# Weighted expert sum of three token tiles moved from VectorE to TensorE

## The chip, the cores and the metric

The kernel is one program on one core of a Trainium2 chip. Its time is the device time in microseconds (us). Engines are named TensorE (PE; PEld for its weight loads), VectorE (DVE), ScalarE (ACT), GpSimd (POOL) and SyncE (SP, which issues most DMAs).

## The reference

One inference step of a two-layer decoder: 512 prompt tokens and 32 sample tokens, 1024 channels, float32. Each layer has a mixer and then a mixture of experts: a router picks for every token one group of experts and in it two experts, and gives each a weight. What the change touches is the last line, the sum over a token's two experts, and the residual add and norm behind it:

```
e_val, e_idx = lax.top_k(jax.nn.softmax(el_sel, axis=-1), TOP_K_IN_GROUP)
e_w = e_val / jnp.sum(e_val, axis=-1, keepdims=True) * g_val
...
act = jax.nn.silu(hg) * hu * combine[..., None].astype(x.dtype)
y = jnp.einsum('mef,efd->md', act, w_down)
...
x = x + hier_moe(rms_norm(x, p['g_ffn'][layer]), ...)     # then rms_norm of the next mixer, or g_final
```

## The kernel before

Tokens stand in five tiles, 0 to 3 of 128 rows and 4 of 32 rows (`ROWS`), in the residual `X` (128 partitions x 5 x 1024). Every matmul is float32. After the router, the program runs 32 experts one after the other with their weights streamed from memory (`experts(n)` on every engine, n = 0 or 1 for the layer). Each expert's outputs are scattered by GpSimd (L631) into a table in DRAM, so that in the end every token has its two expert rows side by side there.

Then comes the combine stage, once per layer. SP fetches the two rows of a token, tile by tile, into `yg[i]` (L497), in the order 0 to 4. `combine(n)` on VectorE (L1179 to 1192) then does two instructions per tile at L1187: X += first row x its weight, X += second row x its weight, with the weights as per-partition scalars in `cw`. The second waits for the first by a semaphore.

In layer 0 the stage goes on as the norm of the next mixer, call 2 of `norm`. ScalarE squares a tile and sums it (L719), takes the root (L721), VectorE the reciprocal (L974), ScalarE scales the tile (L725), TensorE turns it in eight 128x128 transposes (`turn`, L1536) and VectorE moves them out of PSUM with the gain (L981). On VectorE the update of tile s+1 stands ahead of the reciprocal of tile s (L972 to 974), and the transposes of tile s-1 are moved out after that. TensorE takes the tiles in turn; after each `turn(2, i)` stand three matmuls of 128x384 on constants whose result nobody reads (`stay_warm(3, 6)`, L1544, into PSUM bank 6). The transposes use banks 0 to 3. Behind them comes the first projection of the convolution module (L1969).

In layer 1 the stage is the end of the program: update, root and reciprocal as before, then VectorE scales the tile into the output (L1511), and SP stores it. TensorE has nothing to do there.

A float32 matmul against float32 data shows as two matmul records in the trace (two passes); a transpose shows as one.

Of the kernel before, what the change touches and what calls it, by code (L numbers as in the profile page):

```python
# [25 lines left out]
ALU = mybir.AluOpType  # L26
# [3 lines left out]
P = 128  # L30
D = 1024
# [5 lines left out]
TILES = 5  # L37
# [12 lines left out]
SLOTS = 4  # L50
MSLOTS = SLOTS + 2
PIECE = 1024
CK = 31
PE_CONV = (1, 4, 6, 7)
DVE_CONV = tuple(c for c in range(KD) if c not in PE_CONV)
# [2 lines left out]
ODD_ORDER = (4, 2, 3, 0, 1)  # L58
# [75 lines left out]
def program(nc, x_in, w_mix0, kv_in, w_out, w_pw1, w_pw2, w_moe, smalls, consts, masks, rows, st_a, st_c,  # L134
            y_out, k_out, v_out, ua_p_out, ua_s_out, uc_p_out, uc_s_out):
    ctx = ExitStack()
    with ctx:
# [3 lines left out]
        def sem(name):  # L141
            return ctx.enter_context(nc.semaphore(name))
# [34 lines left out]
            return ap.to_broadcast(shape)  # L177


        x_in_done = [sem(f"x_in_done_{i}") for i in range(TILES)]  # L180
        consts_in = sem("consts_in")
        masks_in = sem("masks_in")
        masks_made = sem("masks_made")
        smalls_in = sem("smalls_in")
        dense_w = [sem(f"dense_w{c}") for c in range(4)]
        later_w = [sem(f"later_w{c}") for c in range(3)]
        wout_w = sem("wout_w")
        state_a_in = sem("state_a_in")
        state_c_in = sem("state_c_in")
        row_in = sem("row_in")  # L190

        outs_done = sem("outs_done")
# [65 lines left out]
        class Moe:  # L258

            def __init__(self):  # L260
                self.logits = sem("logits")
                self.gshift = sem("gshift")
                self.gexp = sem("gexp")
                self.eshift = sem("eshift")
                self.eexp = sem("eexp")
                self.picks = sem("picks")
                self.ranks = sem("ranks")

                self.places = sem("places")
                self.table = sem("table")  # L270
                self.tokens = sem("tokens")
                self.jobs = sem("jobs")
                self.xn_out = sem("xn_out")
                self.ix_ready = sem("ix_ready")
                self.iy_ready = sem("iy_ready")
                self.rows_clear = sem("rows_clear")
                self.seen = sem("seen")
                self.rows_in = [sem(f"rows_in_{v}") for v in range(3)]
                self.rows_turned = sem("rows_turned")
                self.rows_kept = sem("rows_kept")  # L280
                self.w_in = [sem(f"w_in_{u}") for u in range(MSLOTS)]
                self.gu_done = sem("gu_done")
                self.sg_ready = sem("sg_ready")
                self.act_ready = sem("act_ready")
                self.at_done = sem("at_done")
                self.at_kept = sem("at_kept")
                self.down_done = sem("down_done")
                self.y_kept = sem("y_kept")
                self.y_out = [sem(f"y_out_{b}") for b in range(3)]
                self.fetched = [sem(f"fetched_{i}") for i in range(TILES)]  # L290
                self.all_out = sem("all_out")
                self.combined = sem("combined")

        class Further:

# [85 lines left out]

        def wait_residual(eng, call, s, i):
            if call == 0:
                eng.wait_ge(x_in_done[i], 16)
            elif call % 2:
                eng.wait_ge(x_half, 10 * (call // 2) + 2 * s + 2)
            else:
                eng.wait_ge(x_updated, TILES * (call // 2 - 1) + s + 1)
# [6 lines left out]
        def turn_bank(call, s, h):  # L395

            return 6 + h if call % 2 else (2 * s + h) % 4

        def diags(n):

# [32 lines left out]
        def _(sp):  # L433
# [1 line left out]
            sp.dma_start(sv[:, :], smalls).then_inc(smalls_in, 16)  # L435

            for i in range(3):
                sp.wait_ge(x_in_done[i], 16)
            sp.dma_start(ring[:, 0, :], w_mix0[0]).then_inc(dense_w[0], 16)
            sp.dma_start(view(A_YT, 4 * P), masks).then_inc(masks_in, 16)  # L440
            sp.dma_start(ring[:, 1, :], w_mix0[1]).then_inc(dense_w[1], 16)
            sp.dma_start(ring[:, 2, :], w_mix0[2]).then_inc(dense_w[2], 16)

# [4 lines left out]
                sp.wait_ge(proj_done, m)  # L448
                sp.dma_start(ring[:, c, 0:n], kv_in[c, :, 0:n]).then_inc(later_w[c], 16)
            sp.wait_ge(proj_done, 23)  # L450
            sp.dma_start(ring[:, 3, 0:4096], w_out).then_inc(wout_w, 16)

            def experts(n):
                for u in (2, 0, 1, 3) if n == 0 else (0, 1, 2, 3):
# [37 lines left out]
            def fetch(n):  # L492

                sp.wait_ge(moe.all_out, n + 1)
                for i in range(TILES):
                    src = ys_dram.rearrange("(t q) c -> t (q c)", q=4)[P * i:P * i + ROWS[i], :]
                    sp.dma_start(yg[i][0:ROWS[i], :], src).then_inc(moe.fetched[i], 16)  # L497

            experts(0)

            for c in range(4):

                if c == 2:
                    fetch(0)
                    sp.wait_ge(moe.fetched[TILES - 2], 16)
                sp.wait_ge(moe.down_done, EXPERTS - MSLOTS + (PW1_SLOT[c] - EXPERTS) % MSLOTS + 1)
                sp.dma_start(ring[:, PW1_SLOT[c], 0:4096], w_pw1[c]).then_inc(dense_w[c], 16)
            sp.wait_ge(hT_ready, 30)
            sp.dma_start(cs[:, :, :, :], st_c).then_inc(state_c_in, 16)
            for c in range(2):  # L510
                sp.wait_ge(z_done, 4 * (c + 1))
                sp.dma_start(ring[:, PW1_SLOT[c], 0:4096], w_pw2[c]).then_inc(later_w[c], 16)
# [13 lines left out]
        def _(pool):  # L526
# [34 lines left out]
            def experts(n):  # L561
# [94 lines left out]
                body(4, False)  # L656
                body(5, False, EXPERTS % MSLOTS)

            experts(0)

            pool.wait_ge(hT_ready, 30)
            nc.gpsimd.memset(cu[:, :, 0:CK - 1], 0.0).then_inc(pool_link, 1)
# [21 lines left out]
            for k in range(KD):  # L684
                pool.wait_ge(centred, KD + k + 1)
                nc.gpsimd.tensor_tensor(sq[:, k, lo:hi], cT[:, k, lo:hi], cT[:, k, lo:hi], ALU.mult
                                        ).then_inc(squared_late, 1)
            experts(1)


        @block.scalar
        def _(act):
            for i in range(TILES):
                act.dma_start(X[0:ROWS[i], i, :], x_in[P * i:P * i + ROWS[i], :]).then_inc(x_in_done[i], 16)
            links = [0]

            def link(ins):
# [242 lines left out]
        def _(dve):  # L940
# [103 lines left out]
                places()  # L1044


            dve.wait_ge(masks_in, 16)
            nc.vector.tensor_copy(mb[:, 0:P], ident).then_inc(masks_made, 1)
            nc.vector.tensor_copy(mb[:, P:5 * P], view(A_YT, 4 * P)).then_inc(masks_made, 1)
            dve.wait_ge(masks_made, 2)  # L1050
# [128 lines left out]
            def combine(n):  # L1179

                def update(i):
                    r = ROWS[i]
                    dve.wait_ge(moe.fetched[i], 16 * (n + 1))
                    for k in range(2):
                        if k:
                            dve.wait_ge(moe.combined, TILES * n + i + 1)
                        nc.vector.scalar_tensor_tensor(out=X[0:r, i, :], in0=yg[i][0:r, D * k:D * k + D],  # L1187
                                                       scalar=cw[0:r, ODD_ORDER.index(i), k:k + 1],
                                                       in1=X[0:r, i, :],
                                                       op0=ALU.mult, op1=ALU.add  # L1190
                                                       ).then_inc(x_updated if k else moe.combined, 1)
                return update

            def routing(n):
# [236 lines left out]
            def glu(c):  # L1431
# [4 lines left out]
                dve.wait_ge(sig_ready, c + 1)  # L1436
                if c == 0:
                    dve.wait_ge(pool_link, 4)
                    dve.wait_ge(state_c_in, 16)
                s = sigm[:, c % 2, :]  # L1440
                link(nc.vector.scalar_tensor_tensor(out=cu[:, c, CK - 1:CK - 1 + HALF], in0=psum[:, b, 0:HALF],
                                                    scalar=ba, in1=s[:, 0:HALF], op0=ALU.add, op1=ALU.mult))
# [74 lines left out]
        def _(pe):  # L1517
# [251 lines left out]
                           start=k == 0, stop=k == KD - 1)  # L1769
                t.then_inc(moe.logits, 1)  # L1770

            pe.wait_ge(wout_w, 16)
            pe.wait_ge(ya_made, 2)
            pe.wait_ge(so_kept, 8)
            pe.wait_ge(o_kept, 2)
# [137 lines left out]

            experts(0)

            for i in range(TILES):
                turn(2, i)
                stay_warm(3, 6)
            pe.wait_ge(hT_ready, 30)
            hT2 = hT_of(2)  # L1920

# [72 lines left out]
            for c in range(2):  # L1994
                pe.wait_ge(later_w[c], 32)
            project(3, cT, KD, lambda k, h: ring[:, PW1_SLOT[h], 512 * k:512 * k + 512], pw2_done,
                    lambda: variance(1))
            experts(1)


def constants():
# [128 lines left out]
```

## Time and profile before

| | us |
|---|---|
| median of three timed runs (lowest, highest) | 1230.31 (1228.34, 1233.59) |
| profiled execution: its own time | 1223.12 |
| profiled execution: span, first to last instruction | 1221.4 |
| TensorE busy in the span | 1054.9 (86%) |
| VectorE busy | 393.9 (32%) |
| ScalarE busy | 212.2 (17%) |
| GpSimd busy | 182.8 (15%) |
| mean granted TensorE clock | 0.948 of full speed |

The span is what the trace covers; the time of the execution is 1.7 us longer. TensorE's busy time is an upper view of it, since matmuls overlap in it. The rows below come from the page of the profile and from the trace of that one execution. Times in them count from the start of the span. A clock of 1.00 is 2.4 GHz, 0.50 is 1.2 GHz. In a timeline, a bracket tells how long the engine was idle before a row and what released it.

### The profile page before, as it was taken

The numbers are of one execution on the slowest core, as the hardware profiler recorded it, in microseconds if no ns is written. First come the engines' busy times: TensorE is split into PE (matmuls) and PEld (weight loads), VectorE is DVE, ScalarE is ACT, GpSimd is POOL, SyncE is SP. The second block draws the span as 40 slices with busy tenths as digits, with TensorE's granted clock in tenths as the row PEclk, the third lists the DMA queues.
The fourth block names the chain that finished last, engine by engine and source line by source line (L and its number), as shares of the span: only waits on it lengthen the run. The fifth ranks groups of instructions, "written<-read, shape, count | busy, mean of one in ns | idle before, by whom it ended". The sixth has DMA issues, their size and how long they took to land.

```text
span 1221.4 us, 18833 instructions
## 1 busy us (share of the span) xinstructions
PE 1054.9 (86%) x7047; PEld 669.2 (55%) x7048; DVE 393.9 (32%) x850; ACT 212.2 (17%) x421; POOL 182.8 (15%) x280
## 2 busy tenths in 40 slices
PE   5999999869899987788399999989969988798890
PEld 4888786554555443344177767644545545454440
DVE  2000002455622111111339899454452111111116
ACT  4010011323301110110230101162110101011112
POOL 1000010000043221211103121110022222232120
PEclk9999999989999989999799999989998999999995
DMA  9422132340579999999641100250087999889835
GB/s 359 179 97 105 47 120 71 114 197 22 229 265 409 408 409 407 406 404 409 278 175 70 69 2 1 60 207 22 35 344 296 407 408 399 347 343 408 327 142 224
DMA packets 72608, 281.58 MB, mean 231 GB/s; under 512 B 11791, under 2 KB 12367, under 8 KB 69265
## 3 DMA queue, kind: packets, MB, share of 16 engines
q1 hardware_dynamic: 55824, 251.51, 52.4%
q0 software_dynamic: 10960, 17.89, 4.1%
q10 hardware_dynamic: 5744, 11.10, 2.8%
q8 instruction: 53, 0.87, 0.3%
q14 instruction: 27, 0.21, 0.0%
HBM read 270.21 MB, written 29.65 MB: 246 GB/s over the span
## 4 chain that ended last, share of the span: by engine, by line
PE 56%; DMA 25%; DVE 12%; ACT 4%; issue 2%; DVEq 0%; ACTq 0%; SPq 0%; POOLq 0%; POOL 0%
DMA ring<-w_moe 15%; PE psum L1606 11%; PE psum L1838 9%; DMA ar<-w_moe 7%; PE psum L1748 5%; PE psum L1969 5%; DVE ar L1459 4%; PE psum L1893 4%; PE psum L1932 3%; PE psum L1601 2%; PE psum L1866 2%; PE psum L1821 1%; PE psum L1768 1%; DVE ar L1225 1%; PE psum L1599 1%
## 5 line engine op out<-in xcount | busy, mean ns | idle before, releaser
L1838 PE MATMUL psum<-ring,ar 128*64 128x256 f32 x1408 | 179.2, 400 | 22.7 <-DMA ring<-w_moe 20.8
L1838 PEld LDWEIGHTS psum<-ring,ar 128*64 128x64 f32 x1408 | 101.8, 143 | 96.3 <-issue 28.2
L1606 PE MATMUL psum<-ar,ring 128*128 128x272 f32 x576 | 132.7, 393 | 0.0
L1969 PE MATMUL psum<-ar,ring 128*128 128x272 f32 x512 | 120.8, 398 | 3.0 <-DVE ar L1445 3.0
L1606 PEld LDWEIGHTS psum<-ar,ring 128*128 128x128 f32 x576 | 109.3, 190 | 22.9 <-issue 0.3
L1969 PEld LDWEIGHTS psum<-ar,ring 128*128 128x128 f32 x512 | 97.9, 192 | 27.9 <-issue 4.2
L1459 DVE SCALAR_TENSOR_TENSOR ar<-ar,sv 128x512 f32<-128x512 f32 x120 | 107.0, 893 | 5.8 <-ACT ar L895 1.9
L1388 DVE COPY ar<-psum 128x128 f32<-128x128 f32 x64 | 18.7, 291 | 265.3 <-PE psum L1883 262.5
L1838 PE MATMUL psum<-ar 128*64 128x256 f32 x640 | 81.8, 400 | 14.9 <-DMA ar<-w_moe 14.9
L1748 PE MATMUL psum<-ring,ar 128*128 128x512 f32 x192 | 87.9, 606 | 0.0
L1893 PE MATMUL psum<-ring,ar 128*64 128x512 f32 x352 | 84.1, 598 | 0.8 <-DVE ar L1388 0.8
L1838 PEld LDWEIGHTS psum<-ar 128*64 128x64 f32 x640 | 45.7, 143 | 50.1 <-DMA ar<-w_moe 17.9
L631 POOL DMA_INDIRECT expert_outputs<-ar,ixy x64 | 63.8, 997 | 55.4 <-POOL ixy L628 55.4
L818 ACT ACTIVATE ar<-psum 128x128 f32<-128x128 f32 x64 | 17.8, 278 | 301.6 <-PE psum L1838 301.6
L827 ACT ACTIVATE ar<-psum 128x512 f32<-128x512 f32 x64 | 38.2, 597 | 127.4 <-PE psum L1893 127.4
L1748 PEld LDWEIGHTS psum<-ring,ar 128*128 128x128 f32 x192 | 35.7, 193 | 39.0 <-issue 38.8
L1059 DVE TENSOR_TENSOR ar<-psum,ar 128x272 f32<-128x272 f32 x2 | 0.9, 442 | 160.8 <-PE psum L1606 160.8
L1370 DVE TENSOR_TENSOR ar<-psum,sv 128x512 f32<-128x512 f32 x64 | 41.2, 685 | 32.2 <-PE psum L1821 32.2
L1381 DVE TENSOR_TENSOR ar<-ar,psum 128x128 f32<-128x128 f32 x64 | 18.4, 288 | 102.2 <-ACT ar L818 102.2
L1544 PE MATMUL psum<-cst 128*128 128x384 f32 x122 | 46.1, 522 | 0.0
L1821 PE MATMUL psum<-cst,ar 128*128 128x128 f32 x256 | 37.9, 292 | 7.6 <-DMA ar<-normed_rows,mb 7.6
L1821 PEld LDWEIGHTS psum<-cst,ar 128*128 128x128 f32 x256 | 31.6, 194 | 20.4 <-issue 11.5
(238 smaller groups left out, 1076.0 us busy)
## 6 DMA issues: line engine op xcount, KB each, us to landing
ring<-w_moe SPq DMA_DIRECT2D x44, 3072.0 KB, 16.8
ar<-w_moe SPq DMA_DIRECT2D x20, 3072.0 KB, 16.7
ring<-w_mix SPq DMA_DIRECT2D x4, 3072.0 KB, 20.7
ring<-w_pw SPq DMA_DIRECT2D x6, 2048.0 KB, 11.3
ring<-expert_outputs SPq DMA_DIRECT2D x8, 1024.0 KB, 8.0
ring<-kv_in SPq DMA_DIRECT2D x2, 2880.0 KB, 11.6
normed_rows<-ar ACTq DMA_DIRECT2D x8, 512.0 KB, 2.6
X<-x_in ACTq DMA_DIRECT2D x4, 512.0 KB, 9.5
```

The lines of the kernel that those rows point to most:

```text
L631: pool.indirect_dma_start(ys_dram, bass.IndirectOffsetOnAxis(ixy[:, b:b + 1], 0), yj[b], None, bounds_check=4 * TOK - 1, oob_is_err=False) ...
L827: nc.scalar.activation(yj[b], psum[:, 4 + u % 2, :], ACT.Copy).then_inc(moe.y_kept, 1)
L1370: nc.vector.tensor_tensor(xt[:, 4 * h:4 * h + 4, :], psum[:, 3 + 4 * h, :].rearrange("p (k t) -> p k t", k=4), bcast(g[:, :, None], [P, 4, ...
L1459: t = nc.vector.scalar_tensor_tensor(out=out, in0=src, scalar=w, in1=out, op0=ALU.mult, op1=ALU.add)
L1544: mm(psum[:, bank, 0:C_SM], ident, cst[:, 0:C_SM], start=True, stop=True)
L1606: t = mm(psum[:, b + h, 0:HALF], w[:, k, P * c:P * c + P], hT[:, k, HALF * h:HALF * h + HALF], start=k == 0, stop=k == KD - 1)
L1748: t = mm(psum[0:r, b + h, :], src[:, k, P * i:P * i + r], weights(k, h), start=k == 0, stop=k == blocks - 1)
L1821: t = tr(psum[:, 3 + 4 * (k // 4), o:o + P], rows_[:, k, :], ident)
L1838: t = mm(psum[64 * f:64 * f + 64, u % 2, 0:2 * P], xt[:, k, 64 * (u % 2):64 * (u % 2) + 64], w[:, k, f, :], start=k == 0, stop=k == KD - 1)
L1893: t = mm(psum[64 * h:64 * h + 64, 4 + u % 2, :], aT[:, 64 * k:64 * k + 64], slot(u % MSLOTS)[:, o:o + 512], start=k == 0, stop=k == 1)
L1932: t = mm(psum[32 * s:32 * s + 32, 4 + i, :], diags(n)[32 * i:32 * i + 32, j, :], cu[32 * i:32 * i + 32, c, j:j + SEQ], start=j < 4, stop=j ...
L1969: t = mm(psum[:, b + h, 0:HALF], w[:, k, o:o + P], hT2[:, k, HALF * h:HALF * h + HALF], start=k == 0, stop=k == KD - 1)
```

## The change

For tiles 1, 2 and 3 (`MIXED`) the weighted sum is made by TensorE. GpSimd builds, after the last experts, two 128x128 diagonal matrices per tile from the identity and the two columns of weights (`weight_diags`, six `tensor_scalar` per layer). `mix_tile` on TensorE multiplies each diagonal with the token's expert row and adds both in PSUM: four matmuls of 128x512 per tile, into banks 6 and 7 (tiles 1 and 3) or 4 and 5 (tile 2). VectorE then does a single addition of X and 1024 columns of PSUM in place of two multiply-adds. Tiles 0 and 4 are summed on VectorE as before.

In layer 0 `mix_tile(0, i + 1)` is put ahead of `turn(2, i)` for i = 0, 1, 2, and the `stay_warm` behind those three turns goes. Behind turns 3 and 4 it stays. In layer 1 the three mixes stand behind the last expert. Tile 3's mix waits until tile 1's PSUM banks are read. Several semaphores are merged into others (the fetches into `tile_in`, with the same waits for data).

```diff
@@ -50,6 +50,7 @@
+MIXED = (1, 2, 3)
...
+        def mixed_bank(i):
+            return 4 if i == 2 else 6
+
+        def weight_diag(j, k):
+            return view(M_G + 2 * D + P * (2 * j + k), P)
...
+            def weight_diags(n):
+                pool.wait_ge(moe.rows_turned, 16 * n + 16)
+                for j, i in enumerate(MIXED):
+                    for k in range(2):
+                        nc.gpsimd.tensor_scalar(weight_diag(j, k), ident, cw[:, ODD_ORDER.index(i), k:k + 1], None, ALU.mult
+                                                ).then_inc(moe.weights_set, 1)
+
             experts(0)
+            weight_diags(0)
...
             experts(1)
+            weight_diags(1)
...
                 def update(i):
                     r = ROWS[i]
-                    dve.wait_ge(moe.fetched[i], 16 * (n + 1))
+                    dve.wait_ge(tile_in[i], 16 * (n + 2))
+                    if i in MIXED:
+                        dve.wait_ge(moe.combined, len(MIXED) * n + MIXED.index(i) + 1)
+                        nc.vector.tensor_tensor(X[0:r, i, :].rearrange("p (h c) -> p h c", h=2),
+                                                X[0:r, i, :].rearrange("p (h c) -> p h c", h=2),
+                                                psum[0:r, mixed_bank(i):mixed_bank(i) + 2, :], ALU.add
+                                                ).then_inc(x_updated, 1)
+                        return
...
+            def mix_tile(n, i):
+
+                j = MIXED.index(i)
+                pe.wait_ge(tile_in[i], 16 * (n + 2))
+                pe.wait_ge(moe.weights_set, 6 * n + 2 * j + 2)
+                if i == 3:
+                    pe.wait_ge(x_updated, TILES * n + 2)
+                for k in range(2):
+                    for h in range(2):
+                        t = mm(psum[:, mixed_bank(i) + h, :], weight_diag(j, k),
+                               yg[i][:, D * k + 512 * h:D * k + 512 * h + 512], start=k == 0, stop=k == 1)
+                t.then_inc(moe.combined, 1)
+
             for i in range(TILES):
+                if i + 1 in MIXED:
+                    mix_tile(0, i + 1)
                 turn(2, i)
-                stay_warm(3, 6)
+                if i >= 3:
+                    stay_warm(3, 6)
             pe.wait_ge(hT_ready, 30)
...
             experts(1)
+            for i in MIXED:
+                mix_tile(1, i)
```

TensorE at the combine stage of layer 0, before: the last down projection (L1893), `turn` of tile 0 (L1536), `stay_warm` (L1544), and the begin of `turn` of tile 1.

```order
L1893 MATMUL psum<-ring,ar 64x512 x3
L1536 MATMUL psum<-cst,ar 128x128 [waits xn_ready]
L1536 MATMUL psum<-cst,ar 128x128 x7
L1544 MATMUL psum<-cst 128x384 x3
L1536 MATMUL psum<-cst,ar 128x128 [waits xn_ready]
```

TensorE at the same place in the changed kernel, where L1914 is the down projection, L1946 a mix and L1557 `turn`, up to the mix of tile 3.

```order
L1914 MATMUL psum<-ring,ar 64x512 x3
L1946 MATMUL psum<-ring,ar 128x512 [waits weights_set,tile_in_1]
L1946 MATMUL psum<-ring,ar 128x512 x3
L1557 MATMUL psum<-cst,ar 128x128 [waits xn_ready]
L1557 MATMUL psum<-cst,ar 128x128 x7
L1946 MATMUL psum<-ring,ar 128x512 [waits weights_set,tile_in_2]
L1946 MATMUL psum<-ring,ar 128x512 x3
L1557 MATMUL psum<-cst,ar 128x128 [waits xn_ready]
L1557 MATMUL psum<-cst,ar 128x128 x7
L1946 MATMUL psum<-ring,ar 128x512 [waits x_updated,weights_set,tile_in_3]
```

The mix of tile 2 stands behind the turn of tile 0, that of tile 3 behind the turn of tile 1.

VectorE at the same place in the changed kernel: both multiply-adds of tile 0 (L1206), the additions of tiles 1, 2 and 3 (L1200), the reciprocals of tiles 0, 1 and 2 (L988), and the move of tile 0's transposes (L995).

```order
L1206 SCALAR_TENSOR_TENSOR X<-ring,cw,X 128x1024 [waits tile_in_0]
L1206 SCALAR_TENSOR_TENSOR X<-ring,cw,X 128x1024 [waits dve_link]
L1200 TENSOR_TENSOR X<-X,psum 128x1024 [waits combined,tile_in_1]
L988 RECIPROCAL stat<-stat 128x1 [waits root_ready]
L1200 TENSOR_TENSOR X<-X,psum 128x1024 [waits combined,tile_in_2]
L988 RECIPROCAL stat<-stat 128x1 [waits root_ready]
L995 TENSOR_TENSOR ar<-psum,sv 128x4x128 [waits turned] x2
L1200 TENSOR_TENSOR X<-X,psum 128x1024 [waits combined,tile_in_3]
L988 RECIPROCAL stat<-stat 128x1 [waits root_ready]
```

Where two multiply-adds of a tile stood, there is one addition that waits for TensorE (`combined`); the reciprocals keep their places behind it.

## Rows read from the trace of the kernel before

**Rows 1.** The page: shares of the chain that ended last, by engine.

```profile
PE 56%; DMA 25%; DVE 12%; ACT 4%; issue 2%; DVEq 0%; ACTq 0%; SPq 0%; POOLq 0%; POOL 0%
```

**Rows 2.** Chain of waits, first combine stage: start us, length us, work.

```profile
596.93 4.87 DMA ring<-expert_outputs
...
608.71 1.97 PE psum L1536 x8
...
610.68 3.34 PE psum L1544 x6
...
614.01 0.87 PE psum L1536 x8
...
614.89 1.94 PE psum L1544 x6
...
625.34 36.67 PE psum L1969 x160
```

**Rows 3.** Instructions by time there: start us, length us, engine, line.

```profile
593.31 0.99 POOL L631 DMA_INDIRECT expert_outputs<-ar,ixy  x1 [0.86 <-POOL ixy L628]
...
607.31 0.17 DVE L974 RECIPROCAL stat<-stat 128x1 f32<-128x1 f32 x1 [0.36 <-ACT stat L721]
...
607.51 1.15 ACT L725 ACTIVATE ar<-X,stat 128x1024 f32<-128x1024 f32 x1 [0.23 <-DVE stat L974]
...
608.56 1.04 ACT L719 ACTIVATE ar<-X 128x1024 f32<-128x1024 f32 x1
...
610.13 1.27 DVE L981 TENSOR_TENSOR ar<-psum,sv 128x512 f32<-128x512 f32 x2
...
615.69 2.57 DVE L1187 SCALAR_TENSOR_TENSOR X<-ar,cw,X 32x1024 f32<-32x1024 f32 x2
```

**Rows 4.** Fetch of tile 1, first and second stage: issue, then median us to landing.

```profile
597.30 0.43 SPq L497 DMA_DIRECT2D ring<-expert_outputs  x1
...
ring<-expert_outputs SPq DMA_DIRECT2D x1, 1024.0 KB, 7.0
...
1194.02 0.42 SPq L497 DMA_DIRECT2D ring<-expert_outputs  x1
...
ring<-expert_outputs SPq DMA_DIRECT2D x1, 1024.0 KB, 7.1
```

**Rows 5.** Chain of waits, a later projection: 512-column passes back to back.

```profile
867.08 10.38 PE psum L1748 x24
```

**Rows 6.** Groups by line, VectorE and GpSimd: count, busy us, mean ns, idle before.

```profile
L1007 DVE TENSOR_TENSOR X<-X,psum 128x512 f32<-128x512 f32 x16 | 11.0, 686 | 21.2 <-PE psum L1748 21.2
...
L1000 DVE TENSOR_TENSOR X<-X,ar 128x1024 f32<-128x1024 f32 x4 | 4.9, 1214 | 0.0
...
L686 POOL TENSOR_TENSOR ar<-ar 128x256 f32<-128x256 f32 x8 | 4.6, 616 | 20.9 <-DVE ar L1483 20.9
```

**Rows 7.** TensorE by time in the first expert phase; brackets: idle before, releaser.

```profile
499.75 3.62 PE L1838 MATMUL psum<-ring,ar 128*64 128x256 f32 x20 [2.99 <-DMA ring<-w_moe]
...
534.25 3.98 PE L1838 MATMUL psum<-ring,ar 128*64 128x256 f32 x20 [2.43 <-DMA ring<-w_moe]
...
567.05 2.38 PE L1838 MATMUL psum<-ar 128*64 128x256 f32 x20 [2.39 <-DMA ar<-w_moe]
```

**Rows 8.** Stretches: us, busy us of each engine, granted clock (PEclk), DMA.

```profile
613.00:614.00 1.00, 1.00 (x5) 0.63 (x4) 0.99 (x2) 0.00 (x0) 0.00 (x0) 0.81 0.95 393
...
918.00:924.00 6.00, 5.92 (x28) 3.77 (x30) 0.53 (x1) 0.00 (x0) 1.02 (x1) 0.50 0.94 343
```

**Rows 9.** Instructions by time at the end of the program, VectorE.

```profile
1198.70 5.12 DVE L1187 SCALAR_TENSOR_TENSOR X<-ring,cw,X 128x1024 f32<-128x1024 f32 x4 [12.46 <-DMA ring<-expert_outputs]
...
1204.39 1.28 DVE L1511 SCALAR_TENSOR_TENSOR ar<-X,stat,ar 128x1024 f32<-128x1024 f32 x1
...
1213.41 2.58 DVE L1187 SCALAR_TENSOR_TENSOR X<-ar,cw,X 32x1024 f32<-32x1024 f32 x2
...
1217.71 1.27 DVE L1511 SCALAR_TENSOR_TENSOR ar<-X,stat,ar 32x1024 f32<-32x1024 f32 x1
```

## Prediction before the run

> **What bounds the kernel now.** I read the page's chain of waits by engine first: TensorE has 56% of it, VectorE 12% [rows 1]. So VectorE's 394 us of work matter only where the chain stands on VectorE, and the two combine stages have to be looked at singly.
>
> Next the chain in time through the combine stage of layer 0 [rows 2]. The fetch of the expert rows is issued at 596.93 and the first tile lands 4.87 us later. VectorE, then ScalarE, hold the chain until the first turn begins on TensorE at 608.71. From there to the first projection at 625.34 the chain is TensorE's own queue: a turn (1.97 us at first, then 0.87), six keep-warm passes (3.34, then 1.94), the next turn, and so on. VectorE is beside the path there: it has a tile ready before TensorE has done its keep-warm passes. From turn to turn it takes 5.3 us at first (608.71 to 614.01) and 2.8 after that (0.87 + 1.94).
>
> In layer 1 the stage is the end of the program [rows 9]. VectorE works without a pause that matters from 1198.70 until the last scaling begins at 1217.71: multiply-adds of 1.28 us (5.12 for four) and scalings of 1.28. There VectorE is the bound and TensorE stands idle. So a saving on VectorE can count in layer 1, and in layer 0 only what the change does to TensorE's queue.
>
> **What is removed.** Per layer six multiply-adds of 1.28 us become three additions. An addition of 1024 columns out of PSUM is not in the trace. Bounds: the same shape from SBUF takes 1.21 us, and two additions of 512 columns from PSUM 2 x 0.686 = 1.37 [rows 6]. I take 1.25, since the former has the shape. A tile then takes VectorE 1.3 us less, 8 us over six tiles. On TensorE 3.34 + 1.94 + 1.94 = 7.2 us of keep-warm passes go in layer 0 [rows 2].
>
> **What a mix costs.** Four float32 matmuls of 512 columns are eight passes. The later projection runs 24 such passes in 10.38 us [rows 5], 0.4325 each, so a warm mix takes 3.46 us, more than the 2.6 us that the two multiply-adds took on VectorE. A cold engine takes about twice as long (a turn 1.97 us at first and 0.87 later, [rows 2]): 0.865 a pass, 6.9 us a mix.
>
> The Trainium skill (TensorE: Matmul & The Clock Gate, Back-to-back issue gap) gives about 0.216 us for a warm matmul of 512 columns, with no word on float32. By that figure a mix would take 4 x 0.216 = 0.86 us, a quarter of what the trace shows; the row decides, and the time by the page stands among the rivals.
>
> TensorE enters both stages cold, since it has nothing to do while the last rows are scattered and fetched. How long it stays at 0.50 once it works: it began at 608.71 and the clock rose within the stretch 613 to 614 (mean 0.81), 4.7 us later; in another place it was still at 0.50 over all of 918 to 924 though TensorE was busy for 5.92 us of the 6 [rows 8]. So the first mix of a stage takes 5.8 us (5.4 passes cold, 2.6 warm) to 6.9 us (all cold). I take 6.0, near the row of this same stage.
>
> **Layer 0, step by step.** Tile 1 is issued at 597.30 and lands 7.0 us later, at 604.3 [rows 4]. Its mix ends at 610.3. Only then can VectorE add tile 1 (611.6), and the reciprocal of tile 0, whose root has been ready since 607.3, stands behind that addition in VectorE's queue: it ends at 611.8 rather than at 607.5. ScalarE's scaling of 1.15 us [rows 3] follows, and the first turn begins at 613.0, 4.3 us later than before.
>
> Then a ring closes that did not exist. The mix of tile 2 stands in TensorE's queue behind the turn of tile 0; the addition of tile 2 waits for that mix; the reciprocal of tile 1 stands behind this addition; the scaling of tile 1 waits for the reciprocal, and the turn of tile 1 for the scaling. One round is turn 0.87, mix 3.46, addition 1.25, reciprocal 0.17, scaling 1.15 and some 0.2 for hand-overs: 7.1 us at a warm clock, with TensorE idle for 2.75 of it. There are two rounds (turn 0 to 1 and 1 to 2).
>
> The idle piece has a price. In the first expert phase twenty passes took 2.38 us after an idle gap of 2.39 us, but 3.62 after one of 2.99 and 3.98 after one of 2.43 [rows 7]: the clock fell, and that cost 1.24 and 1.60 us. A gap of 2.75 us lies between those two, so I add their mean of 1.4 per round: 8.5 us. Turn 2 then begins at 613.0 + 17.0 = 630.0.
>
> From turn 2 to turn 3 nothing of TensorE is waited for. VectorE moves the transposes of tile 1 (1.27), sums tile 4 (2.57) and inverts tile 3's root, ScalarE scales [rows 3]; counted from the addition of tile 3 at 628.5 this gives turn 3 at 634.0. Turn 3 and its keep-warm passes take 0.87 + 1.94 + 1.4 for one more fall, those of tile 4 at most 2.8. The projection begins at 641.0 instead of 625.34: **+15.7 us**. Without any fall of the clock the same steps give 636.8, +11.5. After that point all waits of the convolution, the second layer's loads and experts hang on this projection and move with it, so I let nothing of it be made up.
>
> **Layer 1.** Tile 1 lands at 1194.02 + 7.1 = 1201.1 [rows 4]. Three mixes run without a gap: 1207.1, then warm to 1210.6 and 1214.0. VectorE adds tile 1 until 1208.4 and only then does the first scaling, until 1209.9 (before: 1204.39 + 1.28 = 1205.7, [rows 9]). It adds tile 2 until 1211.9, scales tile 1, adds tile 3 until 1215.3, scales tile 2 until 1216.8, sums tile 4 in 2.58 us until 1219.4, scales tile 3, and begins the last scaling at 1221.0 instead of 1217.71: **+3.3 us**. VectorE gets 4 us shorter here and waits 7 us longer. If all passes ran warm it would be +0.8, if all ran cold +11.2.
>
> **Beside other work.** GpSimd's six products of 128x128 take at most 0.62 us each (the time of 128x256, [rows 6]; nothing below zero can come of added work there), 3.7 us. GpSimd ends its last scatter of layer 0 at 594.3 [rows 3], so they are done at 598, 6 us before tile 1 lands; without that cover they would delay the first mix by at most 3.7 us. The merged semaphores wait for the same data: 0, with no bound of their own to give beyond a wait's hand-over of 0.05 us.
>
> **Sum.** 15.7 + 3.3 = +19.0 us on the profiled execution: a span of 1240.4 and a time of 1242.1 for 1223.12. That execution lies 7 us under the median of the timed runs, 1230.31; the mean of all four times is 1228.8. I set the change on that mean: 1247.8, so 1248. From the median it would be 1249.
>
> **Rivals.**
> 1. The clock stays up over the gaps of 2.75 us, as it did over 2.39. Then it is 11.5 + 3.3 = +14.8: 1243.6. For it: the limit is close. Against it: the 2.43 us gap.
> 2. A mix is cheap, about 0.9 us warm and 1.7 cold, as by the page's figure. This ends on the other side, not slower. The first mix is done at 606.0, so the first turn begins at 608.7 as before; the rounds take 4.5 to 6.4 us, and the projection is some 5 us late. In layer 1 VectorE is held up only a little and ends 1.6 us earlier. Together +3.4: 1232. It decides if a pass takes less than half of the row's 0.4325 us; against it stands that all 24 passes of the row took that.
> 3. TensorE is ready with each mix before VectorE asks, so the 8 us saved on VectorE count in full: 1221. It needs a mix under VectorE's 1.3 us of savings per tile and a mix that does not stand behind a turn. The order of TensorE's instructions speaks against it.
> 4. TensorE never gets warm in either stage: rounds of 1.97 + 6.9 + 2.8 us, the projection 24 us late, layer 1 +11.2: 1264. Against it: the rises after 5 to 6 us of work, and TensorE would work 8.9 us in each such round.
>
> **How the numbers follow.** The forecast with falls 0.56, rival 1 0.26, rival 2 0.09, rival 3 0.04, rival 4 0.05. What a measurement can tell from no change here is about 0.5%, 6.2 us. Forecast, rivals 1 and 4 are slower by more (0.87), rival 2 is within (0.09), rival 3 faster (0.04). The range goes from 1238 (rival 1 on the lowest runs, with the first mixes at 5.8 us) to 1258 (a fall more and colder mixes in layer 1), and leaves out rivals 2, 3 and 4. The likeliest case alone has 1243 to 1254.
>
> **What would show it.** In the changed kernel's trace: a first mix whose passes take some 0.86 us each, and later ones 0.43; TensorE's first turn near 613 and three turns 7 to 9 us apart; VectorE's additions waiting for TensorE by 3 us and more, and ScalarE waiting for the reciprocal; the convolution's first projection at 637 to 641; the last scaling 2 to 5 us later against the last expert than before. It is wrong if the additions don't wait, if turns stand 3 to 5 us apart, or if what layer 0 loses comes back before the experts of layer 1.

## The result and the profile after

The changed kernel is slower: 1247.73 us median of four runs (1245.94 to 1251.68) against 1230.62 for the kernel before; ratio 1.0148, 95% interval [1.0122, 1.0174], that is +18 us with 15 to 21 (the medians lie 17.1 us apart). The forecast was 1248.

The page's chain of the changed kernel, by engine, has hardly moved from [rows 1]: TensorE 57% for 56%, VectorE 12% in both. The shares do not show where 18 us went; the stage does.

```profile
PE 57%; DMA 25%; DVE 12%; ACT 3%; issue 2%; DVEq 0%; SPq 0%; ACTq 0%; POOL 0%; POOLq 0%
```

This is the chain of waits of the changed kernel through the combine stage of layer 0 (start us, length us, work). It answers to [rows 2]; L1946 is a mix, L1200 the addition, L739 ScalarE's scaling, L1557 a turn, L1565 the keep-warm passes, L2006 the projection of the convolution.

```profile
601.24 6.87 DMA ring<-expert_outputs
...
608.15 6.07 PE psum L1946 x8
...
614.32 1.22 DVE X L1200
...
616.85 1.97 PE psum L1557 x8
618.82 3.98 PE psum L1946 x8
...
622.89 1.22 DVE X L1200
...
624.22 1.16 ACT ar L739
...
625.42 1.10 PE psum L1557 x8
626.52 5.15 PE psum L1946 x8
...
631.76 1.22 DVE X L1200
...
638.04 1.97 PE psum L1557 x8
640.01 3.81 PE psum L1565 x6
...
646.57 36.66 PE psum L2006 x160
```

Where one engine held the chain before, three now pass it round: mix, addition, scaling, turn, mix. The turns begin at 616.85, 625.42 and, off these lines, 634.29: rounds of 8.57 and 8.87 us, where the kernel before took 5.3 and then 2.8. The waits of the same stretch, in us in total, times, and the longest, name the ring: VectorE waits for TensorE, ScalarE for VectorE, TensorE for ScalarE.

```profile
DVE X L1200 <- PE psum L1946: 19.7, 3, 7.3
ACT ar L739 <- DVE stat L988: 18.4, 5, 6.4
...
PE psum L1557 <- ACT ar L739: 10.6, 4, 2.7
```

The granted clock shows the other part. In the stretches below (length, busy us of TensorE, its weight loads, VectorE, ScalarE and GpSimd, then the clock; the last two columns are the DMA's), TensorE starts at half clock. It is idle from 622.80 to 625.40 with the clock still up, and then has half clock in the middle of the mix, 627 to 629. In the gap ahead of the turn of tile 3, from 635.40 on, the clock falls before TensorE starts again, and it stands at 0.50 for that whole turn and for the keep-warm passes behind it.

```profile
608.20:613.00 4.80, 4.80 (x6) 2.14 (x7) 0.05 (x1) 2.73 (x4) 0.00 (x0) 0.51 1.04 411
...
622.80:625.40 2.60, 0.00 (x0) 0.00 (x0) 2.48 (x4) 1.18 (x2) 0.00 (x0) 1.00 0.91 391
...
627.00:629.00 2.00, 2.00 (x4) 0.97 (x3) 0.00 (x0) 0.00 (x0) 0.00 (x0) 0.50 0.00 0
...
635.40:638.00 2.60, 0.00 (x0) 0.00 (x0) 2.56 (x5) 1.37 (x3) 0.00 (x0) 0.77 0.00 0
638.00:640.00 2.00, 1.96 (x9) 1.96 (x10) 0.61 (x2) 1.75 (x4) 0.00 (x0) 0.50 0.00 0
640.00:643.00 3.00, 3.00 (x6) 1.50 (x5) 0.74 (x2) 2.00 (x2) 0.00 (x0) 0.50 0.00 0
```

At the end of the program (by time; compare [rows 9]) the three mixes run as one stretch of 24 passes, the first of them at half clock. VectorE waits 5.62 us for the first and 0.82 us for the second, and begins the last scaling at 1246.19.

```profile
1226.68 12.57 PE L1946 MATMUL psum<-ring,ar 128*128 128x512 f32 x24 [12.58 <-DMA ring<-expert_outputs]
...
1232.50 1.22 DVE L1200 TENSOR_TENSOR X<-X,psum 128x1024 f32<-128x1024 f32 x1 [5.62 <-PE psum L1946]
...
1235.93 1.22 DVE L1200 TENSOR_TENSOR X<-X,psum 128x1024 f32<-128x1024 f32 x1 [0.82 <-PE psum L1946]
...
1246.19 1.27 DVE L1532 SCALAR_TENSOR_TENSOR ar<-X,stat,ar 32x1024 f32<-32x1024 f32 x1
```

To compare kernels whose expert phases do not take the same time, I measure each stage from the start of the last expert's last down projection (eight passes of 1.94 us): in layer 0 to the start of the convolution's projection, in layer 1 to the start of the last scaling. The names are those of the experiments below. Each stage is read from one profiled execution, the ratio from the timed runs.

| kernel | layer 0, us | layer 1, us | ratio to before, 95% |
|---|---|---|---|
| before | 35.6 | 31.4 | |
| changed | 52.9 | 34.0 | 1.0148 [1.0122, 1.0174] |
| e1, layer 1 only | 34.9 | 34.0 | 1.0029 [1.0011, 1.0048] |
| e2, layer 0 only | 53.0 | 31.2 | 1.0144 [1.0114, 1.0174] |
| e3, mixes first | 43.3 | 34.1 | 1.0101 [1.0077, 1.0125] |
| e4, gaps filled | 47.5 | 34.1 | 1.0126 [1.0102, 1.0151] |
| e5, reciprocal first | 40.8 | 34.0 | 1.0042 [1.0023, 1.0061] |
| e6, before without keep-warm | 37.3 | 31.0 | 0.9996 [0.9976, 1.0017] |
| e7, layer 1 warm | 34.9 | 32.1 | 0.9997 [0.9973, 1.0021] |
| e8, tile 3 only, warm | 34.9 | 29.8 | 0.9994 [0.9972, 1.0015] |
| e9, order and clock mended | 39.1 | 32.0 | 1.0026 [1.0002, 1.0050] |

Where nothing in a stage differs, it repeats to 0.1 us in most of these profiles: the layer 0 of the changed kernel takes 52.9 and in e2 53.0, its layer 1 34.0 to 34.1 in five of them. Layer 0 as before takes 34.9 in e1, e7 and e8, but 35.6 in before itself, so there a difference under 0.7 us says nothing.

The change adds 17.3 us in layer 0 and 2.6 in layer 1, 19.9 together, within the interval of the ratio. The profiled execution of the changed kernel is longer still, 1251.68 us. It is the slowest of its four runs, and its other 8.5 us lie outside both stages: 3.9 before the first, 4.6 between them (565.8 us for 561.1). e2, which has the same layer 0, takes 562.5 us between the stages, and e9 556.0. e6, which is the kernel before up to its first turn, begins the first stage at 592.95 us where before begins it at 589.62. So I take these for differences between executions. What makes them was not tried.

### The profile page after: what moved, and what is told of

Its sections match the earlier page's. It is cut to its first block, busy times and chain, and to the rows that moved or that the text cites. A ratio compares the mean times of both kernels' runs of the same rounds, so it can differ in the third digit from the quotient of the medians.

```text
span 1249.8 us, 18913 instructions
## 1 busy us (share of the span) xinstructions
PE 1091.3 (87%) x7077; PEld 685.1 (55%) x7078; DVE 386.2 (31%) x844; ACT 212.2 (17%) x421; POOL 189.8 (15%) x292
## 4 chain that ended last, share of the span: by engine, by line
PE 57%; DMA 25%; DVE 12%; ACT 3%; issue 2%; DVEq 0%; SPq 0%; ACTq 0%; POOL 0%; POOLq 0%
DMA ring<-w_moe 15%; PE psum L1627 11%; PE psum L1859 9%; DMA ar<-w_moe 7%; PE psum L1769 5%; PE psum L2006 5%; DVE ar L1480 4%; PE psum L1914 4%; PE psum L1969 3%; PE psum L1887 3%; PE psum L1946 2%; PE psum L1622 2%; PE psum L1842 1%; PE psum L1789 1%; DVE ar L1246 1%
## 5 line engine op out<-in xcount | busy, mean ns | idle before, releaser
L1859 PE MATMUL psum<-ring,ar 128*64 128x256 f32 x1408 | 184.4, 410 | 20.0 <-DMA ring<-w_moe 18.1
L1859 PEld LDWEIGHTS psum<-ring,ar 128*64 128x64 f32 x1408 | 104.6, 147 | 96.2 <-issue 30.9
L2006 PE MATMUL psum<-ar,ring 128*128 128x272 f32 x512 | 120.8, 398 | 2.9 <-DVE ar L1466 2.9
L2006 PEld LDWEIGHTS psum<-ar,ring 128*128 128x128 f32 x512 | 98.2, 193 | 27.7 <-issue 4.2
L1859 PE MATMUL psum<-ar 128*64 128x256 f32 x640 | 85.9, 416 | 13.2 <-DMA ar<-w_moe 13.2
L1769 PE MATMUL psum<-ring,ar 128*128 128x512 f32 x192 | 88.9, 612 | 0.0
L1914 PE MATMUL psum<-ring,ar 128*64 128x512 f32 x352 | 84.1, 599 | 0.8 <-ACT ar L841 0.8
L1946 PE MATMUL psum<-ring,ar 128*128 128x512 f32 x48 | 28.1, 748 | 25.3 <-DMA ring<-expert_outputs 25.3
```

Source lines behind the costliest of these rows:

```text
L1769: t = mm(psum[0:r, b + h, :], src[:, k, P * i:P * i + r], weights(k, h), start=k == 0, stop=k == blocks - 1)
L1859: t = mm(psum[64 * f:64 * f + 64, u % 2, 0:2 * P], xt[:, k, 64 * (u % 2):64 * (u % 2) + 64], w[:, k, f, :], start=k == 0, stop=k == KD - 1)
L1914: t = mm(psum[64 * h:64 * h + 64, 4 + u % 2, :], aT[:, 64 * k:64 * k + 64], slot(u % MSLOTS)[:, o:o + 512], start=k == 0, stop=k == 1)
L1946: t = mm(psum[:, mixed_bank(i) + h, :], weight_diag(j, k), yg[i][:, D * k + 512 * h:D * k + 512 * h + 512], start=k == 0, stop=k == 1)
L2006: t = mm(psum[:, b + h, 0:HALF], w[:, k, o:o + P], hT2[:, k, HALF * h:HALF * h + HALF], start=k == 0, stop=k == KD - 1)
```

## The experiments

**e1: the mixes of layer 1 alone.** Layer 0 sums on VectorE, builds no diagonals and keeps all its keep-warm matmuls.

```diff
-                    if i in MIXED:
+                    if n == 1 and i in MIXED:
...
-                if i + 1 in MIXED:
-                    mix_tile(0, i + 1)
                 turn(2, i)
-                if i >= 3:
-                    stay_warm(3, 6)
+                stay_warm(3, 6)
```

> The mixes of layer 1 alone; layer 0 sums on VectorE as before, with all its keep-warm matmuls. Theory (the two stages add up, layer 0 carries most): layer 0's stage as before (16.6 us from the first turn to the convolution's projection), layer 1's stage about 3 us longer from the last down projection to the last scaling (31.4 us before, 34.0 in the changed kernel): 1233 to 1234. Rival A (layer 1 carries it, or the two stages' costs are not separate): 10 us or more slower. Rival B (VectorE's saving of 4 us counts where VectorE is the bound): 2 to 3 us faster than before.

Measured: 1230.3 against 1228.34, ratio 1.0029. Layer 1's stage takes 34.0 us, as forecast, and layer 0's 34.9. The time lies 3 us under the stated one; the kernel before also ran 2 us faster here. Rival A is out. Rival B is out too: VectorE is the bound in this stage, has 4 us less to do, and still ends later. The rows by time show the 24 passes and the last scaling:

```profile
1203.64 12.60 PE L1945 MATMUL psum<-ring,ar 128*128 128x512 f32 x24 [12.53 <-DMA ring<-expert_outputs]
...
1223.18 1.27 DVE L1531 SCALAR_TENSOR_TENSOR ar<-X,stat,ar 32x1024 f32<-32x1024 f32 x1
```

**e2: the mixes of layer 0 alone.** Layer 1 sums on VectorE and builds no diagonals.

```diff
-            for i in MIXED:
-                mix_tile(1, i)
...
+                    if n == 0 and i in MIXED:
```

> The mixes of layer 0 alone; layer 1 sums on VectorE as before. Theory: the ring of turn, mix, addition, reciprocal and scaling and the cold clock in it cost 15 to 17 us by themselves: 1245 to 1248, nearly the whole loss. Rival (layer 1 carries it): 1235 or less.

Measured: 1245.95, ratio 1.0144, nearly the whole loss, with a stage of 53.0 us. e1 and e2 add up to the change within their intervals. The projection begins at 648.62:

```profile
648.62 36.83 PE L2005 MATMUL psum<-ar,ring 128*128 128x272 f32 x160
```

**e3: the mixes ahead of all turns.**

```diff
+            for i in MIXED:
+                mix_tile(0, i)
             for i in range(TILES):
-                if i + 1 in MIXED:
-                    mix_tile(0, i + 1)
                 turn(2, i)
```

> As the changed kernel, but in layer 0 the three mixes stand ahead of all turns in TensorE's queue, so that no mix waits behind a turn. Theory (the ring, that is the place of the mixes in the queue): the mixes run back to back from the landing of tile 1, about 6 + 3.5 + 3.5 us, the additions of VectorE follow them at 3.5 us, the turns come close behind, and the projection begins 4 to 8 us later than before instead of 17: 1236 to 1240. Rival (the cost of the mixes' own passes on TensorE, 6 + 2 x 3.5 = 13 us less the 7 us of keep-warm, or the cold clock, wherever the mixes stand): within 3 us of the changed kernel, 1245 to 1251.

Measured: 1238.61, ratio 1.0101; the stage is 43.3 us, 7.7 over before and 9.6 under the change. No other instruction was moved, so the place in the queue is worth about half of the stage's loss. By the times it is less sure: the ratio leaves 9.5 to 15.4 us of the change's 15 to 21. What remains in the stage is a different delay: the first turn waits for 24 passes.

```profile
605.88 12.92 PE L1946 MATMUL psum<-ring,ar 128*128 128x512 f32 x24 [12.75 <-DMA ring<-expert_outputs]
...
618.64 1.91 PE L1557 MATMUL psum<-cst,ar 128*128 128x128 f32 x16
...
634.50 36.83 PE L2006 MATMUL psum<-ar,ring 128*128 128x272 f32 x160
```

The passes take 12.92 us, and the first sixteen transposes follow at 618.64 without a pause. In the kernel before, the first turn came 19.1 us after the last down projection began; here it is 27.5.

**e4: the gaps filled.** Three matmuls on constants behind each mix and behind the turn of tile 2.

```diff
                     mix_tile(0, i + 1)
+                    stay_warm(3, 6 if i == 1 else 4)
                 turn(2, i)
-                if i >= 3:
+                if i >= 2:
```

> As the changed kernel, with three matmuls of 128x384 on constants put into each idle gap of TensorE in layer 0 (behind each mix and behind the turn of tile 2; 1.94 us warm each, the gaps are 2.64 us). Theory: of the 17 us of layer 0 some 5 to 6 are the clock (mixes of 4.0 and 5.15 us for 3.46, turns of 1.97 for 0.87, the keep-warm behind turn 3 in 3.8 for 1.94); with the gaps filled the rounds shrink from 8.6 and 8.9 us to 7.1 to 7.5 and the projection begins 5 to 6 us earlier than in the changed kernel: 1241 to 1243. Rival A (the clock has no part; the filling matmuls only delay): same or up to 4 us slower. Rival B (the clock is nearly all of it): 1232 to 1236.

Measured: 1242.0, ratio 1.0126. The stage is 47.5 us, 5.4 less than the change, although TensorE has more to do. The granted clock (same columns as above) is 1.00 from the end of the first mix to the projection,

```profile
612.00:638.70 26.70, 23.87 (x94) 13.35 (x93) 11.85 (x20) 12.36 (x18) 0.30 (x1) 1.00 0.43 163
```

and by time the mixes take 3.6 us and a round 7.17 (615.01 to 622.18), as the theory had it. By the stage both rivals are out: the clock is a part of 5.4 us, not all and not nothing. The times alone put only rival B out, since the interval of this ratio, 1.0102 to 1.0151, overlaps that of the change.

```profile
615.94 3.60 PE L1946 MATMUL psum<-ring,ar 128*128 128x512 f32 x8
...
622.18 1.09 PE L1557 MATMUL psum<-cst,ar 128*128 128x128 f32 x8 [0.70 <-ACT ar L739]
...
638.70 36.83 PE L2007 MATMUL psum<-ar,ring 128*128 128x272 f32 x160
```

**e5: the reciprocal ahead of the next addition**, on VectorE in layer 0. TensorE's queue is that of the change.

```diff
-                        elif s + 1 < TILES:
-                            update(order[s + 1])
                         dve.wait_ge(root_ready, TILES * call + s + 1)
                         nc.vector.reciprocal(stat[0:r, 2, i:i + 1], stat[0:r, 1, i:i + 1]).then_inc(inv_ready, 1)
+                        if ahead and s + 1 < TILES:
+                            update(order[s + 1])
```

> As the changed kernel, but in layer 0's stage VectorE's reciprocal of tile s stands ahead of the addition of tile s+1, so that it no longer waits for a mix; TensorE's queue is as in the changed kernel. Theory (a ring over two queues; it opens when either order changes): the first turn begins as soon as the first mix is done (about 6 us after tile 1 lands), turn and mix follow with little idle time at 4.3 us a round, and the projection begins 5 to 8 us later than before instead of 17: 1236 to 1239. Rival (the place of the mixes in TensorE's queue alone makes the wait): within 3 us of the changed kernel, 1244 to 1250.

Measured: 1233.0 against 1228.48, ratio 1.0042; the stage is 40.8 us, 12.0 less than the change. One VectorE instruction per tile in another place gives back most of layer 0's loss. By time, the first reciprocal and the turns of tiles 0, 1 and 3:

```profile
610.56 0.16 DVE L986 RECIPROCAL stat<-stat 128x1 f32<-128x1 f32 x1 [2.88 <-ACT stat L735]
...
613.63 1.04 PE L1557 MATMUL psum<-cst,ar 128*128 128x128 f32 x8
...
618.07 1.09 PE L1557 MATMUL psum<-cst,ar 128*128 128x128 f32 x8
...
626.86 1.97 PE L1557 MATMUL psum<-cst,ar 128*128 128x128 f32 x8 [3.39 <-ACT ar L739]
```

The reciprocal ends while the first mix still runs, so the first turn follows the mix at once, and rounds are 4.4 us (613.63 to 618.07, and the next turn at 622.43). The turn of tile 3 comes after an idle gap of 3.39 us and is cold, 1.97. The stages add 5.3 + 2.6 = 7.9 us to before's profile, a little more than the 2.8 to 7.5 of the ratio; this difference stays open. My stated time, 1236 to 1239, was too high.

**e6: the kernel before without three keep-warms**, and with no mix.

```diff
                 turn(2, i)
-                stay_warm(3, 6)
+                if i >= 3:
+                    stay_warm(3, 6)
```

> The kernel before, with nothing changed but that the keep-warm matmuls behind the turns of tiles 0, 1 and 2 of layer 0 are gone; no mix anywhere. Theory (the loss comes with the mixes' ring; without the keep-warm the turns wait for ScalarE's scaling instead, 3 us a tile, and the clock stays low until the end of the stage): 0 to 3 us slower, 1228 to 1232. Rival A (taking the keep-warm away is what costs, by the clock in this stage and in the projection behind it): 6 us or more slower. Rival B (the keep-warm was pure delay): 5 us faster.

Measured: 1228.59 against 1228.48, ratio 0.9996. The stage is 1.7 us longer, which the times cannot tell from nothing. Both rivals are out: without mixes, the keep-warm matmuls were neither a thing that is missed nor a delay worth having back. By time: the turns stay at 1.97 us and wait for ScalarE, and the last keep-warms are cold too.

```profile
618.57 1.97 PE L1536 MATMUL psum<-cst,ar 128*128 128x128 f32 x8 [1.81 <-ACT ar L725]
...
624.08 3.53 PE L1544 MATMUL psum<-cst 128*128 128x384 f32 x6
```

**e7: layer 1 alone, TensorE warm.** As e1, with TensorE working on constants until about the landing of tile 1.

```diff
+            stay_warm(19)
             for i in MIXED:
                 mix_tile(1, i)
```

> Only the mixes of layer 1, as in the run before with layer 1 alone, but TensorE works on constants (19 matmuls of 128x384, 12.3 us) from the last down projection until about the landing of tile 1, so that the first mix begins at the full clock. Theory (the cold clock makes 2.5 us of the 2.6 that layer 1 loses): from the last down projection to the last scaling 31.5 to 32.5 us, against 34.0 cold and 31.4 before; 1228 to 1230. Rival (a mix takes longer than the work that it takes off VectorE, whatever the clock): 33.5 us or more.

Measured: 1228.49, ratio 0.9997. The stage is 32.1 us, 1.9 less than e1 and 0.7 more than before. By time: 24 passes in 10.57 us instead of 12.57, but VectorE still waits 3.63 us for the first.

```profile
1203.66 10.57 PE L1945 MATMUL psum<-ring,ar 128*128 128x512 f32 x24 [0.25 <-DMA ring<-expert_outputs]
...
1207.47 1.22 DVE L1199 TENSOR_TENSOR X<-X,psum 128x1024 f32<-128x1024 f32 x1 [3.63 <-PE psum L1945]
```

So the cold clock makes about three quarters of layer 1's loss in the stage. Without it the mixes still bring no gain.

**e8: a version that might beat both.** Layer 0 as before; in layer 1 only tile 3 on TensorE, kept at work until it lands, and VectorE scales tile 4 ahead of tile 3.

```diff
-MIXED = (1, 2, 3)
+MIXED = (3,)
+LAST_ORDER = (0, 1, 2, 4, 3)
...
+            stay_warm(28)
             for i in MIXED:
                 mix_tile(1, i)
```

> A version that may beat both: layer 0 as before; in layer 1 only tile 3, which lands last, is mixed on TensorE, kept at work on constants until then (28 matmuls of 128x384), while VectorE sums tiles 0, 1, 2 and 4 as before and scales tile 4 ahead of tile 3. Theory (TensorE helps only where its mix runs beside VectorE's own work): the mix is done before VectorE asks for it, VectorE saves 1.3 us, last scaling 1 to 1.5 us earlier after the last down projection than before (30 to 30.4 us against 31.4): ratio 0.998 to 1.0. Rival: VectorE waits for the mix all the same and the end is as before or later.

Measured: 1227.88 against 1228.48, ratio 0.9994 [0.9972, 1.0015]. By its trace the stage is 29.8 us, 1.6 less than before: VectorE's addition waits for nothing, since the mix ended at 1214.7 beside VectorE's other work. Not all of it reaches the end of the program. From the start of the last scaling to the end of the span it is 4.3 us here and 3.7 before; the last tile to be scaled and stored now has 128 rows in place of 32. What is left, 1.0 us, is under 0.1% of the time, and twelve runs cannot tell it from no change. The new order was not run without the mix, so the share of each is open.

```profile
1211.04 3.70 PE L1946 MATMUL psum<-ring,ar 128*128 128x512 f32 x8 [1.39 <-DMA ring<-expert_outputs]
...
1216.30 1.22 DVE L1200 TENSOR_TENSOR X<-X,psum 128x1024 f32<-128x1024 f32 x1
...
1219.26 1.28 DVE L1532 SCALAR_TENSOR_TENSOR ar<-X,stat,ar 128x1024 f32<-128x1024 f32 x1
```

**e9: both causes taken away**, all mixes kept: e5's order, constants ahead of the mixes in both layers, and three more behind the turn of tile 2.

```diff
+            stay_warm(19)
             for i in range(TILES):
                 if i + 1 in MIXED:
                     mix_tile(0, i + 1)
                 turn(2, i)
-                if i >= 3:
-                    stay_warm(3, 6)
+                if i >= 2:
+                    stay_warm(3, 4)
...
+            stay_warm(19)
             for i in MIXED:
                 mix_tile(1, i)
```

> All mixes of the change, with both causes taken away: VectorE's reciprocal ahead of the next addition in layer 0, and TensorE at work on constants (19 matmuls of 128x384) from the last down projection until about the landing of tile 1 in both layers, and three more behind the turn of tile 2. Theory (order and clock are nearly the whole loss; what remains is that a mix takes TensorE 3.5 us where VectorE needs 2.6 for the multiply-adds): from the last down projection to the convolution's projection 36.5 to 38.5 us (35.0 to 35.6 with the multiply-adds, 40.8 with the order alone mended), layer 1 as in the run with layer 1 warm, 32.1: 1230 to 1233, ratio 1.001 to 1.004. Rival (the mixes now also give VectorE's time back): 1226 or less. Rival (something else in the change costs, the diagonals on GpSimd or the merged semaphores): 1236 or more.

Measured: 1232.73 against 1228.2, ratio 1.0026 [1.0002, 1.0050], as the theory had it; the stage of layer 0 is 39.1 us, 0.6 over what I had stated. By time, turns, a mix and the projection:

```profile
614.33 1.09 PE L1557 MATMUL psum<-cst,ar 128*128 128x128 f32 x8 [0.59 <-ACT ar L739]
...
615.26 3.60 PE L1946 MATMUL psum<-ring,ar 128*128 128x512 f32 x8
...
618.69 1.04 PE L1557 MATMUL psum<-cst,ar 128*128 128x128 f32 x8
...
623.13 1.09 PE L1557 MATMUL psum<-cst,ar 128*128 128x128 f32 x8
...
627.44 1.09 PE L1557 MATMUL psum<-cst,ar 128*128 128x128 f32 x8 [1.28 <-ACT ar L739]
...
634.25 36.83 PE L2007 MATMUL psum<-ar,ring 128*128 128x272 f32 x160
```

A turn and a mix stand back to back, 4.36 and 4.44 us a round, where the kernel before took 5.1 by time (its first turn was cold) and 2.8. Of the 3.6 us by which the stage is still longer than before, 0.1 come ahead of the first turn (19.2 us after the last down projection for 19.1) and 0.9 in the two rounds. The other 2.6 come behind the turn of tile 2 (11.1 us to the projection for 8.5). VectorE can add tile 3 only when its mix has ended at 623.2, and the turns of tiles 3 and 4 then wait 1.28 and 1.14 us for ScalarE. So the remaining loss is that the last mix ends late in a full TensorE queue. The merged semaphores are no part of it: e1, e7 and e8 have them too, and their layer 0 takes 34.9 us. The diagonals are no part either: in the changed kernel they were done 6 us before the first mix could begin (below), and here that mix waits for its fetch.

## Why the prediction was right

*The price of a mix.* Eight passes at 0.4325 us was the step on which everything stood. Warm mixes take 3.6 us by their span (e4, e9), and 24 passes 10.57 (e7). Rival 2, a quarter of that, is out. Here the rows stand against the figure of the Trainium skill (TensorE: Matmul & The Clock Gate, Back-to-back issue gap), which that section gives for an isolated matmul, without a type. The measurement decides: 24 passes in 10.57 us are 0.44 us each, two to a float32 matmul. Rival 3 is out too, since VectorE waited 19.7 us for the three mixes of layer 0 and 6.4 for the first two of layer 1.

*The first mix.* Predicted 6.0 us in both layers, measured 6.07 and about 5.8.

*The first turn.* Predicted 4.3 us later. From the last scatter (593.31 before, [rows 3]; 597.21 after, below) it was 15.4 us and is 19.6: +4.2.

*The rounds.* Predicted 7.1 us and 1.4 for a fall of the clock, 8.5 together; measured 8.57 and 8.87. e4 separates the two parts: 7.17 us with the clock held up, so the falls cost 1.40 and 1.70. That three falls were allowed for and three came is in part luck: they did not come where I put them, one to each gap. The clock was down for the turn of tile 0 and the start of the mix behind it, then up over the next gap and down in the mix of tile 3, then up over the turn of tile 2. That the ring needs both orders is shown by e5 and e3: changing VectorE's alone opens it, and so does changing TensorE's alone, which costs the other delay.

*Turn 3 and what follows.* The one term that was too small. I had 4.2 us for the turn of tile 3 and its keep-warm passes, with one fall at 1.4; they took 1.97 + 3.81 = 5.8, at half clock nearly throughout. That is the 1.6 us between the predicted 15.7 and the measured 17.3; the other steps were off by 0.4 us and less and cancel. The cost of a fall was read from rows of twenty passes that ran the first of them at full clock, as the clock of the kernel before shows (0.68 over the two us behind 500, where the row of 499.75 stands):

```profile
500.00:502.00 2.00, 2.00 (x16) 1.22 (x14) 0.00 (x0) 0.00 (x0) 0.00 (x0) 0.68 1.02 399
```

In the changed kernel the clock had fallen inside the gap ahead of the turn, and all of this work met it at 0.50.

*Layer 1.* Predicted +3.3, measured +2.6: the first mix began 14.5 us after the last down projection where I had 14.8, it was 0.2 us shorter, and the additions took 1.22 us rather than 1.25. The mechanism, VectorE waiting for the cold first mix, is shown by e7.

*GpSimd's diagonals.* At most 3.7 us, hidden, I said. The rows by time of the changed kernel give 3.52 us, done at 601.85, 6 us before tile 1's mix could begin:

```profile
597.21 0.99 POOL L636 DMA_INDIRECT expert_outputs<-ar,ixy  x1 [0.86 <-POOL ixy L633]
598.33 3.52 POOL L668 TENSOR_SCALAR ar<-cst,cw 128x128 f32<-128x128 f32 x6
```

*Nothing made up later.* From the projection to the last down projection, before takes 561.1 us, and the kernels with most of layer 0's loss take 561.7 (e3), 561.8 (e4), 562.5 (e2), 564.3 (e5) and 565.8 (the change). Layer 0's loss is not recovered.

*Rivals 1 and 4.* With the clock up in all gaps the stage would have been e4's, 5.4 us shorter. With the clock never up, mixes of 6.9 us would stand in every round; they took 3.98 and 5.15.

The two over- and undersized terms (+0.7 and -1.6) partly cancel: 19.0 predicted, 19.9 by the stages, 18 by the runs. That 1248 meets 1247.73 so closely is luck: it was set on 1228.8 for the kernel before, which stood at 1230.62 beside the changed one.

## What to carry to other kernels

Before work goes to an idle engine, put it into that engine's queue and into the queue that waits for it, row by row, and look for a ring: here a mix behind a turn and a reciprocal behind an addition made three engines take turns, and moving one small instruction per tile took back 12 of 17 us. Price the work on the engine that gets it, at the clock it will have there: here a tile's diagonal matmuls in float32 take 3.6 us warm, and 6.1 from a cold start, for what two multiply-adds do in 2.6. A free engine helps only where its result is ready before it is asked for, as with the last tile in e8.

## What was not expected of the hardware

In this trace the length of an idle gap alone does not decide whether the clock falls. The four gaps ahead of the turns of tiles 0 to 3 of the changed kernel are 2.64 to 2.65 us long, and they show three pictures. The turns of tiles 0 and 3 ran at half clock (1.97 us). The turn of tile 1 ran at full clock (1.10) and the mix behind it mostly at half (5.15). The turn of tile 2 ran at full clock (1.09), with nothing behind it before the next gap. What decides between them was not tried. The turns of tiles 2 and 3, with their gaps:

```profile
634.29 1.09 PE L1557 MATMUL psum<-cst,ar 128*128 128x128 f32 x8 [2.64 <-ACT ar L739]
...
638.04 1.97 PE L1557 MATMUL psum<-cst,ar 128*128 128x128 f32 x8 [2.65 <-ACT ar L739]
```

An addition of 1024 columns out of PSUM takes 1.22 us, the same as 1.21 from SBUF [rows 6].
